# Sixteen transposes of the identity ahead of a tile's transposes, in the first norm and at the borders to the MLP

### What is the reference?

```
h = rmsnorm(x, g_mix_pre)
proj = h @ w_in                        # q, k, v of two attention groups, and a forget gate
y = concat(rmsnorm(fox_attention), rmsnorm(chunked_attention))
x = x + rmsnorm(y @ w_out, g_mix_post)
h = rmsnorm(x, g_mem_pre)
x = x + rmsnorm(cross_attention(h, mem), g_mem_post)
h = rmsnorm(x, g_ff_pre)
y = square(relu(h @ w_ff1)) @ w_ff2
x = x + rmsnorm(y, g_ff_post)
```

### Which lines change?

In `tr` on PE the bank is now taken first and the wait for the normalised tile (`dv_xn`) comes after it. Between the two, in the first norm (all four tiles) and in the norm before the MLP of every block (tiles 1, 2 and 3, not tile 0), stand sixteen transposes of the bf16 identity into that same bank. The tile's own eight transposes then write over them. That is 16 places, 4 and 12, and 256 more transposes on PE. They read only the constant `cbf`. No other engine has a new instruction, and for the other norms only the order of two waits changes.

```
         def tr(u):
             _, site, I, t = u
+            b = take_bank(u)[:].bitcast(BF16).rearrange("p (c q) -> p c q", c=8)
+            if (site, I) == ("mix", 0) or site == "ff" and t:
+                for c in range(16):
+                    eng.transpose(b[:, c % 8, :], ident_bf, ident_bf)
             pe.wait_ge(s["dv_xn"], n["dv_xn", u[1:]])
-            b = take_bank(u)[:].bitcast(BF16).rearrange("p (c q) -> p c q", c=8)
             xn = xnp(site, I, t)
```

### What does the profiler show before the change?

The page is one execution under the profiler, slowest core; times in us unless marked ns, Lnnn a source line. Parts: engine busy times, 40 slices in busy tenths (PEclk is TensorE's granted clock), DMA queues, the critical chain, the costliest instruction groups (busy, mean ns, idle before and its releaser), DMA issues.

```text
span 1165.8 us, 23478 instructions; the slowest of 8 cores (1157.3 to 1165.8 us)
## 1 busy us (share of the span) xinstructions
PE 1038.7 (89%) x7776; PEld 600.1 (51%) x7776; DVE 558.2 (48%) x1229; ACT 585.8 (50%) x1425; POOL 96.3 (8%) x129
## 2 busy tenths in 40 slices
PE   5898879978999996896899999689799989989996
PEld 3344534434456772343445688344344656654585
DVE  3455565467651123746674221463666454374303
ACT  3444465758653444566665355467766342444211
POOL 2000101010100010000000001000000101010000
PEclk9998999989999998899899999999989999999999
DMA  9946989466796679793699767979299899979961
GB/s 170 172 126 105 176 122 153 68 101 118 110 136 117 119 110 226 129 133 48 105 131 139 128 117 114 203 122 139 28 183 127 133 166 162 164 104 184 171 114 73
DMA packets 99300, 152.85 MB, mean 131 GB/s; under 512 B 7408, under 2 KB 85488, under 8 KB 94960
## 3 DMA queue, kind: packets, MB, share of 16 engines
q0 software_dynamic: 89680, 117.46, 70.2%
q1 hardware_dynamic: 9072, 33.56, 9.4%
q10 hardware_dynamic: 432, 0.32, 0.1%
HBM read 260.40 MB, written 8.39 MB: 231 GB/s over the span
## 4 chain that ended last, share of the span: by engine, by line
PE 67%; ACT 11%; DVE 7%; issue 7%; DMA 5%; ACTq 1%; POOL 0%; DVEq 0%; SPq 0%; POOLq 0%
PE bank L649 45%; PE bank L842 17%; PE bank L757 3%; ACT pt L931 3%; DMA wsl<-w_in 3%; DMA gbc<-g_mix_post 2%; ACT arena L879 2%; ACT junk L951 2%; PE bank L659 1%; ACT pt L879 1%; DVE actT L1080 1%; DVE xres L1222 1%; DMA arena<-x 1%; ACTq L444 1%; DVE fkT L1222 1%
## 5 line engine op out<-in xcount | busy, mean ns | idle before, releaser
L649 PE MATMUL bank<-actT,wsl 128*128 128x512 bf16 x1568 | 366.5, 386 | 12.1 <-DMA wsl<-w_in 4.1
L649 PEld LDWEIGHTS bank<-actT,wsl 128*128 128x128 bf16 x1568 | 148.8, 99 | 199.6 <-issue 42.8
L931 ACT ACTIVATE pt<-bank,biasI 128x512 bf16<-128x512 f32 (+3 forms) x288 | 159.1, 635 | 101.5 <-PE bank L649 101.0
L649 PE MATMUL bank<-wsl,actT 128*128 128x512 bf16 x704 | 175.3, 403 | 29.5 <-DVE arena L1208 20.8
L842 PE MATMUL bank<-wsl,arena 128*128 128x256 bf16 x1664 | 190.9, 274 | 2.3 <-ACT pt L931 1.9
L842 PEld LDWEIGHTS bank<-wsl,arena 128*128 128x128 bf16 x1664 | 160.7, 98 | 33.9 <-issue 13.8
L649 PEld LDWEIGHTS bank<-wsl,actT 128*128 128x128 bf16 x704 | 69.3, 102 | 121.7 <-issue 57.4
L984 ACT ACTIVATE f32p<-bank 128x512 f32<-128x512 f32 x128 | 76.3, 599 | 105.4 <-PE bank L649 102.9
L1238 DVE TENSOR_TENSOR arena<-f32p 128x512 bf16<-128x512 f32 x128 | 87.8, 690 | 76.8 <-ACT f32p L984 75.8
L931 ACT ACTIVATE pt<-bank,small 128x128 bf16<-128x128 f32 (+3 forms) x192 | 85.6, 533 | 8.2 <-PE bank L649 6.9
L1301 POOL DMA_DIRECT2D wsl<-w_ff x54 | 38.7, 717 | 464.1 <-PE bank L649 373.3
(11 more groups left out here) (152 smaller groups left out, 1110.9 us busy)
## 6 DMA issues: line engine op xcount, KB each, us to landing
wsl<-w_ff POOLq DMA_DIRECT2D x54, 1024.0 KB, 11.6
wsl<-w_in POOLq DMA_DIRECT2D x16, 1024.0 KB, 11.6
arena<-x SPq DMA_DIRECT2D x16, 512.0 KB, 8.8
wsl<-w_mq POOLq DMA_DIRECT2D x8, 1024.0 KB, 19.3
wsl<-w_mo POOLq DMA_DIRECT2D x8, 1024.0 KB, 16.7
xres<-x SPq DMA_DIRECT2D x12, 512.0 KB, 14.9
wsl<-w_out POOLq DMA_DIRECT2D x6, 1024.0 KB, 11.2
out<-xres SPq DMA_DIRECT2D x12, 512.0 KB, 9.6
```

Source lines behind the costliest of these rows:

```text
L649: inst = eng.matmul(out, lhsT=l, rhs=r, start=(first and i == 0), stop=(last and i == len(pairs) - 1))
L931: eng.activation(out=pt_of(u)[:, n0:n1], in_=bank_of(u)[:, n0:n1], func=AF.Exp, bias=bias, scale=1.0).then_inc(s["ac_ex"], 1)
```

### How fast was the old version?

| | |
|---|---|
| Time, 3 runs | 1167.44, 1167.71 (median), 1169.15 us |
| Profiled execution | 1167.36 us, of it the span of the slowest core (3) 1165.8 us |
| Spans of the eight cores | 1157.3 to 1165.8 us |
| Mean granted clock of TensorE | 0.964 on core 3, 0.964 to 0.972 on all |
| Busy on core 3 | PE 1038.7 us (89%), DVE 558.2, ACT 585.8, POOL 96.3 |

### Did it help?

Change in run time: -0.34%.

| | before | changed |
|---|---|---|
| Time, median (8 runs each) | 1167.63 us | 1164.35 us |
| Ratio | | 0.9966 [0.9954, 0.9979] |
| Profiled: span of the slowest core | 1165.8 us (core 3) | 1163.1 us (core 2) |
| Mean of the eight spans | 1161.3 us | 1159.3 us |
| Mean granted clock, by core | 0.964 to 0.972 | 0.968 to 0.973 |

The kernel is faster by 0.34%, some 4.0 us by the ratio and 3.3 by the medians; 1163.6 was predicted. In some runs of every kernel the cores of one die or both have a lower clock and the time is longer: the medians are over all runs, the ratios leave out the clearly slow ones, and the intervals of e1_order to e4_mm are wide because milder ones remain in them. The slowest core of the profile is now core 2, so rows of the two pages are of different cores.

A forecast was written before the change was run, and what follows sets the result against it. PE, 67% of the chain that ended last, and its repeatedly falling clock were taken as the bound. -2.6 - 2.2 + 0.7 = -4.1 us on the profiled 1167.4 gave 1163.3, for the median 1163.6; range 1160.6 to 1169.2.

The forecast's parts named there:

- First norm, 0: First norm: PE early or late changes nothing, since matmuls behind fq wait 4.07 us for slab fk; 0 us.
- Do transposes keep the clock up?: PE clock: whether identity transposes hold it; two places on core 3 spoke for, the Trainium skill against; leaned to yes.
- Held in blocks 0 and 2, not in block 1.: MLP borders: clock stays up where 1.4 and 0.5 us of wait remain, not where 3.7 and 2.6 remain.
- Rival 4: MLP borders: clock falls later, so more dense work runs slow; +4.1 us, 1171.8; chance 0.10.
- Block 0, -2.6: MLP border of block 0: half of 4.40 us dense work at half clock plus 0.4 for slow transposes; -2.6 us.
- Block 2, -2.2 + 0.2: MLP border of block 2: half of 3.66 us plus 0.4 gained, -2.2 us; tile 1's filler costs +0.2.
- Block 1, 0: MLP border of block 1: waits hide the filler's cost, but the clock isn't held, so no gain; 0 us.
- Block 3, +0.5: MLP border of block 3: filler of tiles 2 and 3 is partly unhidden; cost taken as +0.5 us.
- Sum, -4.1: Whole kernel: -2.6 - 2.2 + 0.7 = -4.1 us, likeliest case, chance 0.35.
- Rival 1: MLP borders of blocks 0, 1 and 2 all hold the clock; another -2.6 us, 1161.0; chance 0.15.
- Rival 2: Whole kernel: transposes don't count, the clock falls as before, costs stay; +1.3 us, 1169.0; chance 0.20.
- Rival 3: MLP borders: only one holds the clock, or half the gain is given back; -1.6 us, 1166.1; chance 0.20.

The follow-up runs named there:

- e1_order: Kernel before with the bank taken ahead of the wait for the normalised tile, no filler transposes; ratio to before 1.0006, 1168.06 us.
- e4_mm: Changed kernel with each of the 256 identity transposes replaced by a plain bf16 matmul of 128 columns; ratio to before 0.9929, 1163.83 us.
- e2_first: Changed kernel with the sixteen transposes in the first norm only, none at the borders to the MLP; ratio to before 0.9998, 1167.49 us.
- e5_two: Changed kernel with the sixteen only ahead of tiles 2 and 3 at the MLP borders of blocks 0 and 2; ratio to before 0.997, 1163.1 us.
- e6_long: Changed kernel with 48 transposes ahead of tile 1 and 32 ahead of tile 3 in block 1; ratio to before 0.9927, 1159.12 us.
- e7_behind: Changed kernel with the sixteen placed behind the wait for the normalised tile; ratio to before 1.0014, 1169.97 us.
- e8_fit: Changed kernel with fillers cut to some 90% of each wait, also at other norms, none in first norm and block 3; ratio to before 0.9937, 1159.84 us.

### Why was the prediction right, and where it wasn't?

The time was forecast at 1163.6 us, range 1160.6 to 1169.2; 1164.35 was measured. The mechanism, filler in PE's waits that keeps dense matmuls off the half clock, is what the runs show. How the filler does it, and two of the sizes, were not as written. By its steps:

1. **First norm, 0.** Right. On five cores the clock was up for fq, 2.5 us were gained there on core 3, and the wait for fk took them. e2_first has that part alone: 0.9998. "Ending near 33.7" was one core's number; over the cores it scatters from 33 to 37 in both kernels.
2. **Do transposes keep the clock up?** They bring it back as matmuls of as many columns do, by e4_mm.
3. **"Held in blocks 0 and 2, not in block 1."** The blocks are the right ones, the word isn't. Tile 3 of block 0 was to find the clock never down. On six of the eight cores it fell all the same, at the place of before: 11.5 to 12.8 us behind the start of tile 0's gain, before 11.4 to 13.0. It came back after 3.4 us in place of 10.2. I had the filler prevent the fall; it mostly ends it, before the dense work starts. Rival 4 had the fall come later; it came no later, and the filler of tile 3, with the attention ahead of it, was the dense work after which the clock rose. In block 2, tile 3's eight took 1.05, not the 0.61 that I named as the mark.
4. **Block 0, -2.6.** Measured -2.4, and the closeness is in part luck. The stretch that was priced gave -2.2 by the second relu. The rest, -2.8 in all by the thirteenth, comes from the second stretch at 269 us, which the prediction didn't have: a term that it put at nothing.
5. **Block 2, -2.2 + 0.2.** This term was mis-sized: -1.2. Of the 6.8 us at 0.50 near tiles 2 and 3, 3.4 remain on every core, and tile 3's eight stay at half clock on core 2 (1.05), so their 0.4 didn't come. The price of the dense stretch was that of one core, and the cores differ: from the start of tile 0's gain to the first relu it was 23.6 to 24.8 us before, and it is 22.6 to 22.8 on seven cores of the changed kernel but 23.8 on core 3, where the stretch still reaches into the dense work. The +0.2 of tile 1 can't be seen (e5_two leaves it out and is no faster).
6. **Block 1, 0.** -0.3 by the borders, within their scatter. The reason that I gave, idle time left over, isn't shown. e6_long fits it: with more filler and less idle time 3.5 us come. But e7_behind leaves more idle time than the changed kernel, and f1 starts at the full clock. The number was near, the reason is open.
7. **Block 3, +0.5.** +0.4, and 0.45 by e5_two.
8. **Sum, -4.1.** The borders give -3.5, with all of block 0's second stretch -3.9, the ratio -4.0. The sum is this near because block 2 gave 0.8 us less than its terms and block 0's unseen stretch and block 1 gave some of it back.

**Rivals.** Rival 1, all three borders, didn't come about with this dose; e6_long made it so, and its price of another -2.6 was low, since 3.5 us came. Rival 2 fell with the stretches above, where the clock is up in the changed kernel, and with e4_mm. Rival 3, one border or half given back, would be 1166.1, a ratio of 0.9987; the interval ends at 0.9979, and two borders gave.

Still open: what decides in block 1, since neither the idle time left nor the count of transposes alone fits the changed kernel, e6_long and e7_behind together; and why e8_fit, whose borders are longer between tile 0 and tile 3, loses as much there as its clock wins.

### What carries over to other kernels?

Where dense work starts behind a chain of short waits, price it by what the trace shows at half clock, on every core and as far as slow stretches follow, not only the first. Put the filler ahead of the wait for the tile, where it is free, with a count that still fits when the clock is down; where the clock doesn't fall anyway, as in block 3, the filler is pure cost. Judge it by the dense matmuls behind the wait and by the time, not by the mean clock: e8_fit has the best clock and no better time. And ask what the faster engine waits for next; in the first norm it was a transfer that hadn't moved.

### What did the runs show of the hardware that I had not expected?

- The clock can be back before the program's own dense matmuls start: on core 2, in block 0, it was down for 3.34 us of attention and transposes of a constant (sixteen in 1.88 us), and up again for tile 3's eight (0.65).
- One slow stretch can be followed by another. In block 0 of before 3.4 us at 0.50 came some 10 us after the first had ended, on all eight cores; with the fillers it was gone on all eight.
- The dose isn't linear. Eight per wait: borders -0.6 us in all, ratio 1.001. Sixteen: -3.5 us, 0.9966. 48 and 32 in the two long waits: 0.9927.
- The filler worked on the clock behind the wait as well as ahead of it (e7_behind: 6.8 us at 0.50 in block 1 against 12.8, with a wait of 3.48 us left idle), but there it costs 0.89 us each.
- Matmul and transpose of 128 columns are alike to the clock and nearly in time: sixteen in 1.82 and 1.88 us where both ran partly at half clock.
